# Norm spreads and decay/beta columns as rounded-pair products in a two-layer decoder step

## The chip, the cores and the metric

The kernel runs on one core of one Trainium2 chip. The metric is the device time of one execution in microseconds. Before the change three runs took 1487.74 to 1492.77 us, with a median of 1491.71.

## The reference

One inference step of a two-layer decoder trunk over T = 320 tokens (256 of a prompt, 8 sequences of 8 sampled tokens), width 1024. Each layer projects `x @ w_in` and feeds three branches (pooling, convolution, gated delta rule); then a layer norm, a feed-forward (dense in the first layer, 8 experts with 2 chosen in the second) and another layer norm. What matters here is the head of the delta branch:

```python
qkv, nb_qkv = causal_depthwise(p[..., QKV_OFF:QKV_OFF + QKV_WIDTH], buf_qkv, w_short)
qkv = jax.nn.silu(qkv)
q = l2norm(qkv[..., :DN_QK].reshape(B, T, DN_HEADS, DN_DK)) * (DN_DK ** -0.5)
k = l2norm(qkv[..., DN_QK:2 * DN_QK].reshape(B, T, DN_HEADS, DN_DK))
...
a_raw = p[..., DNA_OFF:DNA_OFF + DN_HEADS].astype(jnp.float32)
g = -jnp.exp(a_log.astype(jnp.float32)) * jax.nn.softplus(a_raw + dt_bias.astype(jnp.float32))
beta = jax.nn.sigmoid(p[..., DNB_OFF:DNB_OFF + DN_HEADS].astype(jnp.float32))
o, S_new = gated_delta_chunked(q, k, v, g, beta, S0)
```

So eight columns of `w_in` (four heads' decay, four heads' beta) are projected apart from the wide parts, and the eight inverse norms of q and k (four heads each, one row per head and tensor) have to be spread over 128 partitions to scale q and k.

## The kernel before, in words

Channels lie on the 128 partitions and the 320 tokens in the free dimension. A wide projection is cut into units of 128 output columns: a unit is eight k-steps of three products of fp32r type (`mm3`, lines 1090 to 1094), the weight remainder with the rounded input, the rounded weight with the input remainder, and rounded with rounded, so 24 products of 320 columns. ScalarE rounds a unit's weights (`head`, L676), VectorE makes their remainder `Wl` (`wrest`, L1960), TensorE multiplies, ScalarE evicts (`unit`, L694 to L698 for the first twelve units).

The order of the work is one hand-written list, `STEPS` (lines 372 to 475), which every engine walks through, each doing its own part of a step. For each of the twelve q/k/v units `u` (0 to 11) it holds, in this order: the four quarters of the unit's products (behind the second one the norm sum `ssq` of unit `u - 3`), the eviction, `qact(u - 1)` (ScalarE's tanh and square, L756 and L761; VectorE's product, L1636) and `qconv(u)` (VectorE's short convolution, L1624 and L1622). At a quarter 0 stands the rounding and the remainder of unit `u + 2`. Two more steps lie in between: `("ab", 0)`, the decay/beta columns, behind `u == 3`, and `("ab", 1)` in `u == 5`. `root` follows `u == 10`.

The columns: `eight` (L1148) multiplies the full fp32 weights `wsm`, in a window of 72 columns (`WIN`), with `X`, eight k-steps, into bank 6. ScalarE copies the result to `std` (L772). At `("ab", 1)` TensorE transposes it to tokens on partitions (`by_token`, L1160), ScalarE copies (L776), VectorE adds the bias (L1655), ScalarE makes Abs, Exp, Ln, Exp, Tanh (L779 to L783) with two table loads, VectorE goes on (L1659 to L1665) and writes the decays along (`decays_along`, L1807).

The norms: `ssq` (L1146) sums the squares with `picked(i)`, a window into the constant `pick`, so that unit `i`'s sum lands in row `i` of bank 4. ScalarE takes the root (L766), VectorE the reciprocal (L1669) into `rstd`. The products `n0` to `n7` (L1218, full fp32) spread row `i` over all partitions with the identity's column `i`, and VectorE scales q (`n0` to `n3`) or k (`n4` to `n7`) by them (L1830). In the list of products of the delta rule `n4` to `n7` stand before `kt` (L1239), which waits for the scaling of `n7`; `n0` to `n3` stand between the first steps of the triangular inverse (`t1`, `x1`, `y1`, `t2`).

Of the kernel before, what the change touches and what calls it, by code (L numbers as in the profile page):

```python
# [21 lines left out]
H = 4  # L22
# [40 lines left out]

CON = {}
_at = 0
for _n, _w in (("ident", 128), ("ones", 1), ("pick", 15), ("cum_p", 128), ("blk_p", 128), ("strict_p", 128), ("cum_s", 64),
               ("blk_s", 64), ("strict_s", 64), ("ind_p", 8), ("ind_s", 8), ("lev", 6 * 128), ("lev0t", 128),
               ("invcnt", 64), ("before", 64),
               ("upto", 128), ("slot", 128), ("tok", 3)):
    CON[_n] = (_at, _w)  # L70
    _at += _w
# [3 lines left out]
def build(nc, io):  # L75
# [8 lines left out]
    with ctx:  # L84
# [6 lines left out]
        def lay(at, *plan):  # L91
# [7 lines left out]


        (con, par, X, Xh, Xl, raw, Wh, Wl, wsm, sq, std, rstd, ab, sc, gs, tmp3, gate, posm,
         gslot, flag, warm, row, TOP) = lay(
            0, ("con", [128, NCON], f32), ("par", [128, DEPTH, NPAR], f32),
            ("X", [128, KT, T], f32),
            ("Xh", [128, KT, T], f32r), ("Xl", [128, KT, T], f32r),
# [7 lines left out]
            ("tmp3", [128, 3, 3, 4], f32),  # L113
            ("gate", [128, 3, NE + 1], f32), ("posm", [128, 3, NE + 1], f32),
            ("gslot", [128, NE], f32), ("flag", [128, 1], mybir.dt.int32), ("warm", [1, 1], f32),
            ("row", [128, NE], mybir.dt.int32))

        SQAT = sum(size(s) for s in ([1, NCON], [1, DEPTH, NPAR], [1, KT, T], [1, KT, T], [1, KT, T], [1, 3, 2, UNIT],
                                     [1, 3, UNIT], [1, 3, UNIT], [1, KT, 8]))
# [20 lines left out]
            ("yb", [128, 2, T], f32))  # L140

        gb, dec, uu, wT, vn, tt = XX, YY, XX, T1, NN, yb
        (vblk, _) = lay(E3 - size([1, 2, T]) - 4 * size([1, H, 128]), ("vblk", [128, NSEQ, 128], f32))
        (pw, _) = lay(max(E1, E2), ("pw", [128, 2, PB + SEQ], f32))
        (dh, _) = lay(max(E1, E2), ("dh", [128, 3, T], f32r))
        (dl, _) = lay(TEMP + 7 * size([1, H, 128]), ("dl", [128, 3, T], f32r))
# [48 lines left out]
        def spread(i):  # L195
            return C("ident")[:, i:i + 1].broadcast_to([128, 128])

        def P(l, name, i=0):
            o, _ = PAR[name]
            return par[:, l, o + i:o + i + 1]  # L200
# [17 lines left out]
        qc_done, qt_done, qs_done, sqr_done = sem("qc_done"), sem("qt_done"), sem("qs_done"), sem("sqr_done")  # L218
        ssq_done, nrm_root, nrm_inv = sem("ssq_done"), sem("nrm_root"), sem("nrm_inv")
        tails_done = sem("tails_done")  # L220
        ab_done, ab_copied, ab_act, ab_dve = sem("ab_done"), sem("ab_copied"), sem("ab_act"), sem("ab_dve")
        glu_done, tap_made, tap_added, z_done, d_made = sem("glu_done"), sem("tap_made"), sem("tap_added"), sem("z_done"), sem("d_made")
        ln_sum, ln_cent, ln_sq, ln_sqs = sem("ln_sum"), sem("ln_cent"), sem("ln_sq"), sem("ln_sqs")
# [153 lines left out]
        for u in range(N_QKV):  # L377
            quarters = whole(u)
            STEPS += quarters[:2] + ([("ssq", u - 3)] if 3 <= u < 11 else []) + quarters[2:3]
            STEPS += ([("ab", 1)] if u == 5 else []) + quarters[3:]  # L380
            STEPS += ([("qact", u - 1)] if u else []) + [("qconv", u)]
            STEPS += [("ab", 0)] if u == 3 else []
            STEPS += [("root", 0)] if u == 10 else []

        fill = []
# [268 lines left out]
        def _(act):  # L654
# [113 lines left out]
            def ab_part(l, stage):  # L768

                if stage == 0:  # L770
                    act.wait_ge(ab_made, l + 1)
                    act.activation(std[0:WIN, :], PS[6][0:WIN, 0:T], ACT.Copy).then_inc(ab_moved, 1)  # L772
                    return
                act.wait_ge(ab_done, l + 1)
                for t in range(3):
                    ins = act.activation(ab[0:rows(t), t, :], PS[7][0:rows(t), WIN * t:WIN * t + 8], ACT.Copy)  # L776
                ins.then_inc(ab_copied, 1)
                act.wait_ge(ab_dve, 2 * l + 1)
                link(act.activation(tmp3[:, 1, :, :], tmp3[:, 0, :, :], ACT.Abs))  # L779
                link(act.activation(tmp3[:, 1, :, :], tmp3[:, 1, :, :], ACT.Exp, scale=-1.0))  # L780
                act.activation(tmp3[:, 1, :, :], tmp3[:, 1, :, :], ACT.Ln, bias=1.0).then_inc(ab_act, 1)
                act.activation(tmp3[:, 2, 0, :], par[:, l, PAR["a_log"][0]:PAR["a_log"][0] + 4], ACT.Exp).then_inc(ab_act, 1)
                act.activation(sc[:, 1, :, :], ab[:, :, 4:8], ACT.Tanh, scale=0.5).then_inc(ab_act, 1)  # L783
# [305 lines left out]
        def _(pe):  # L1089
# [58 lines left out]
            def eight(at, bank, x_ready, made):  # L1148

                for k in range(KT):  # L1150
                    if x_ready:
                        pe.wait_ge(aff_done, x_ready + k + 1)
                    ins = pe.matmul(bank[0:WIN, 0:T], wsm[:, at + 8 * k:at + 8 * k + WIN], X[:, k, :], start=(k == 0),
                                    stop=(k == KT - 1))
                ins.then_inc(made, 1)
# [7 lines left out]
            def ab_part(l, stage):  # L1163

                if stage == 0:
                    pe.wait_ge(state_in, 48 * (l + 1))
                    eight(WAB, PS[6], shifts(l, 1) - KT if l else 0, ab_made)
                else:
                    pe.wait_ge(ab_moved, l + 1)
                    by_token(PS[7], ab_done)  # L1170
# [16 lines left out]
            def delta(l, t, name):  # L1187
# [26 lines left out]
                        if h < 2:  # L1214
                            ins.then_inc(rms_sum, 1)
                elif name[0] == "n":
                    pe.wait_ge(nrm_inv, l + 1)
                    ins = pe.matmul(b[:, 0:T], spread(int(name[1])), rstd[:, :], start=True, stop=True)  # L1218
                elif name[0] == "b":
                    pe.wait_ge(rms_inv, l + 1)  # L1220
                    ins = pe.matmul(b[:, 0:T], spread(int(name[1])), rstd[:, :], start=True, stop=True)
# [373 lines left out]
        def _(dve):  # L1595
# [56 lines left out]
            def ab_part(l):  # L1652
                a = PAR["dt"][0]
                dve.wait_ge(ab_copied, l + 1)
                dve.tensor_tensor(tmp3[:, 0, :, :], ab[:, :, 0:4], over(par[:, l, a:a + 4], 3), ALU.add).then_inc(ab_dve, 1)  # L1655
                dve.wait_ge(ab_act, 3 * l + 3)
                dve.wait_ge(ab_dve, 2 * l + 1)

                link(dve.scalar_tensor_tensor(out=tmp3[:, 1, :, :], in0=tmp3[:, 0, :, :], scalar=0.0, in1=tmp3[:, 1, :, :],  # L1659
                                              op0=ALU.max, op1=ALU.add))  # L1660
                link(dve.scalar_tensor_tensor(out=sc[:, 0, :, :], in0=tmp3[:, 1, :, :], scalar=-1.0,
                                              in1=over(tmp3[:, 2, 0, :], 3), op0=ALU.mult, op1=ALU.mult))

                link(dve.tensor_scalar(sc[:, 1, :, :], sc[:, 1, :, :], 0.5, 0.5, ALU.mult, ALU.add))
                dve.tensor_scalar(sc[:, 2, :, :], sc[:, 1, :, :], 0.5, None, ALU.mult).then_inc(ab_dve, 1)  # L1665

            def root(l):
                dve.wait_ge(nrm_root, l + 1)
                dve.reciprocal(rstd[:, :], std[:, :]).then_inc(nrm_inv, 1)  # L1669

            summed = [0]

# [128 lines left out]

            def decays_along(l, t):

                dve.wait_ge(ab_dve, 2 * l + 2)
                if t:
                    dve.wait_ge(*read(l, t - 1, "p1"))
                dve.tensor_copy(gb[:, :, :], along(sc[:, 0, t, :], 128)).then_inc(gb_made, 1)  # L1807
# [401 lines left out]
            for l in range(DEPTH):  # L2209
                for kind, x in steps_of(l):  # L2210
# [4 lines left out]
                    elif kind == "qconv":  # L2215
                        qconv(l, x)
                    elif kind == "qact":
                        qact(l, x)
                    elif kind == "glu":
                        glu(l, x)  # L2220
                    elif (kind, x) == ("ab", 1):
                        ab_part(l)
                        decays_along(l, 0)
                    elif kind == "root":
                        root(l)
                    elif kind == "pool":
                        pool(l, *x)
                    elif kind == "cnorm":
                        cnorm(l, x)
                    elif kind == "dsplit":  # L2230
                        dsplit(l, x)
                    elif kind == "csplit":
                        csplit(l)
                    elif kind == "ln":
                        ln(l, x)
                    elif kind == "delta":
                        if x == (0, "gc"):
                            if l:
                                dve.wait_ge(out_done, l * NOUT * 16)
                            dve.memset(S[:, :, :], 0.0).then_inc(s_zero, 1)  # L2240
                        delta(l, *x)
                    elif kind == "osplit":
                        osplit(l, x)
                    elif kind == "vblk":
                        vblk_of(l, x)
                    elif kind == "rest":
                        wrest(l * NU + x)
                    elif kind == "rms":
                        rms(l, x)
                    elif kind == "mix":  # L2250
                        mix(l, x)
# [19 lines left out]
def _constants():  # L2271
# [7 lines left out]

    put("ident", (i == j).astype(np.float32))  # L2280
    put("ones", np.ones((128, 1), np.float32))
    put("pick", np.tile((np.arange(15) == 7).astype(np.float32), (128, 1)))
    for p, n, c in (("p", 128, CHUNK), ("s", 64, TS)):
        a, b = i[:n], j[:, :n]
        same = a // c == b // c
# [112 lines left out]
```

## Time and profile before

| what | value |
|---|---|
| median of three runs | 1491.71 us |
| profiled execution | 1495.95 us |
| its span, first to last instruction | 1494.4 us |
| TensorE busy, share of the span | 1414.9 us, 95% |
| VectorE busy | 1112.7 us, 74% |
| ScalarE busy | 892.6 us, 60% |
| mean granted TensorE clock | 0.98 |

The span is that of one profiled execution. A busy TensorE is not TensorE at its peak, since products are pipelined and their ends are modelled: where one starts behind another, the distance of the starts is what it costs. In the timelines a row gives the start, the duration, the engine, the line, the operation with its tiles and forms, the count of merged instructions, and in brackets the idle time ahead with what ended it. PEclk is the granted clock as a share of full speed.

### The profile page before, as it was taken

What the parts mean: (1) busy time and instruction counts of PE and PEld (TensorE: products, weight loads), DVE (VectorE), ACT (ScalarE), POOL (GpSimd) and SP (SyncE); (2) the same over time, 40 slices, a digit from 0 to 9 for tenths busy, and PEclk for the clock granted to TensorE, in tenths of its full rate; (3) what the DMA queues carried; (4) which work ended last, traced back from release to release, by engine and by line L of the source; (5) the groups of instructions that cost most, each with busy time, mean ns of one, the idle gap of its engine ahead of it and who ended that gap; (6) DMA issues with size and microseconds to landing.
All of it is one profiled execution on the core that took longest, in us unless ns stands there. A gap on an engine that the chain in (4) does not pass through costs nothing.

```text
span 1494.4 us, 22817 instructions
## 1 busy us (share of the span) xinstructions
PE 1414.9 (95%) x8591; PEld 1289.5 (86%) x8591; DVE 1112.7 (74%) x1542; ACT 892.6 (60%) x1597; POOL 308.7 (21%) x295
## 2 busy tenths in 40 slices
PE   7999999999799999989999999997999999999995
PEld 7899999888699999978998998885888888888883
DVE  6888676769744354388887767696889899889984
ACT  5677786632434234256787866323687687677772
POOL 0058587001000000100486860010300000000001
PEclk9999899999999999989999999998999999999997
DMA  7332134422455355332321344225798898899880
GB/s 271 113 114 89 54 114 120 169 72 105 144 167 181 103 156 159 124 116 96 128 89 61 115 117 166 82 95 207 288 374 328 303 394 344 292 376 364 291 302 37
DMA packets 59076, 269.64 MB, mean 180 GB/s; under 512 B 9232, under 2 KB 9872, under 8 KB 50128
## 3 DMA queue, kind: packets, MB, share of 16 engines
q1 hardware_dynamic: 57552, 263.11, 49.8%
q0 software_dynamic: 1408, 4.99, 0.9%
q8 instruction: 73, 1.20, 0.3%
q14 instruction: 43, 0.35, 0.1%
HBM read 258.21 MB, written 9.86 MB: 179 GB/s over the span
## 4 chain that ended last, share of the span: by engine, by line
PE 77%; DVE 17%; issue 3%; ACT 3%; DMA 0%; DVEq 0%; POOL 0%; ACTq 0%; POOLq 0%
PE ps L1092 13%; PE ps L1094 12%; PE ps L1093 12%; PE ps L1437 7%; PE ps L1439 7%; PE ps L1438 7%; DVE ml L2099 2%; DVE Wl L1960 2%; PE ps L1266 2%; PE ps L1184 1%; PE ps L1259 1%; PE ps L1325 1%; PE ps L1309 1%; DVE kT L1622 1%; PE ps L1454 1%
## 5 line engine op out<-in xcount | busy, mean ns | idle before, releaser
L1092 PE MATMUL ps<-Xh,Wl 128*128 128x320 f32 x964 | 324.3, 336 | 22.8 <-DVE Wl L1955 8.1
L2099 DVE TENSOR_TENSOR ml<-mraw,mh 128x1408 fp32r<-128x1408 f32 (+1 forms) x216 | 307.0, 1458 | 35.5 <-ACT mh L973 35.1
L973 ACT ACTIVATE mh<-mraw 128x1408 fp32r<-128x1408 f32 (+1 forms) x216 | 267.6, 1254 | 104.0 <-PE ps L1439 81.1
L599 POOL TENSOR_TENSOR cacc<-cacc,G 128x320 f32<-128x320 f32 x240 | 260.6, 1086 | 242.3 <-ACT G L747 210.2
L1093 PE MATMUL ps<-Xl,Wh 128*128 128x320 f32 x964 | 301.4, 313 | 0.0
L1094 PE MATMUL ps<-Xh,Wh 128*128 128x320 f32 x964 | 301.4, 313 | 0.0
L1092 PEld LDWEIGHTS ps<-Xh,Wl 128*128 128x128 f32 x964 | 184.9, 192 | 31.9 <-DVE Wl L1960 9.3
L1960 DVE TENSOR_TENSOR Wl<-raw,Wh 128x1024 fp32r<-128x1024 f32 x137 | 184.4, 1349 | 12.2 <-ACT Wh L676 11.4
L1093 PEld LDWEIGHTS ps<-Xl,Wh 128*128 128x128 f32 x964 | 185.0, 192 | 3.2
L1094 PEld LDWEIGHTS ps<-Xh,Wh 128*128 128x128 f32 x964 | 184.2, 191 | 0.0
L676 ACT ACTIVATE Wh<-raw 128x1024 fp32r<-128x1024 f32 x137 | 143.6, 1050 | 33.0 <-PE ps L1094 29.1
L920 ACT ACTIVATE fh<-fraw 128x1024 fp32r<-128x1024 f32 (+1 forms) x60 | 68.3, 1144 | 125.3 <-PE ps L1094 125.1
L746 ACT ACTIVATE G<-cxp,par 128x256 f32<-128x256 f32 x240 | 120.4, 502 | 18.8 <-POOL cacc L599 17.6
L1437 PE MATMUL ps<-mh,xel 128*128 128x512 f32 x336 | 128.1, 381 | 0.7 <-issue 0.6
L1711 DVE TENSOR_TENSOR fl<-fraw,fh 128x1024 fp32r<-128x1024 f32 (+1 forms) x60 | 79.6, 1331 | 65.1 <-ACT fh L920 65.0
L1438 PE MATMUL ps<-ml,xeh 128*128 128x512 f32 x336 | 127.1, 378 | 0.0
L1439 PE MATMUL ps<-mh,xeh 128*128 128x512 f32 x336 | 127.1, 378 | 0.0
L1092 PE MATMUL ps<-Xh,fl 128*128 128x320 f32 x352 | 109.9, 312 | 9.7 <-DVE Xl L1743 5.4
L1094 PE MATMUL ps<-Xh,fh 128*128 128x320 f32 x352 | 109.1, 310 | 0.0
L1093 PE MATMUL ps<-Xl,fh 128*128 128x320 f32 x352 | 109.1, 310 | 0.0
L585 POOL TENSOR_TENSOR rstd<-acc 128x320 f32<-128x320 f32 x2 | 1.7, 873 | 395.2 <-DVE acc L2039 223.8
L747 ACT ACTIVATE G<-cxs,par 128x64 f32<-128x64 f32 x240 | 81.9, 341 | 0.0
(351 smaller groups left out, 2835.4 us busy)
## 6 DMA issues: line engine op xcount, KB each, us to landing
mraw<-w_moe SPq DMA_DIRECT2D x128, 704.0 KB, 8.2
raw<-w_mix SPq DMA_DIRECT2D x67, 1024.0 KB, 4.9
mraw<-w_moe SPq DMA_DIRECT2D x88, 512.0 KB, 4.6
fraw<-w_ffn SPq DMA_DIRECT2D x44, 512.0 KB, 3.6
fraw<-w_ffn SPq DMA_DIRECT2D x16, 704.0 KB, 4.1
Ss<-st_delta SPq DMA_DIRECT2D x2, 2048.0 KB, 9.7
o_delta_s<-Ss SPq DMA_DIRECT2D x8, 512.0 KB, 2.6
raw<-w_mix SPq DMA_DIRECT2D x4, 512.0 KB, 4.7
```

The lines of the kernel that those rows point to most:

```text
L599: pool.tensor_tensor(cacc[:, i, :], cacc[:, i, :], G[:, 20 + n % 4, :], ALU.add).then_inc(tap_added, 1)
L676: act.activation(Wh[:, n % 3, :], raw[:, b % 3, u % 2, :], ACT.Copy).then_inc(w_hi, 1)
L746: act.activation(dst[:, 0:SEQ], cxp[:, i, k:k + SEQ], f, scale=w, **kw)
L973: act.activation(mh[:, n % MS, 0:w], mraw[:, n % MRAW, 0:w], ACT.Copy).then_inc(m_hi, 1)
L1092: pe.matmul(out, wl, xh, start=start, stop=False)
L1093: pe.matmul(out, wh, xl, start=False, stop=False)
L1094: return pe.matmul(out, wh, xh, start=False, stop=stop)
L1437: pe.matmul(o, xl, mh[:, n % MS, s], start=first, stop=False)
L1438: pe.matmul(o, xh, ml[:, n % MS, s], start=False, stop=False)
L1439: ins = pe.matmul(o, xh, mh[:, n % MS, s], start=False, stop=last)
L1960: dve.tensor_tensor(Wl[:, n % 3, :], raw[:, b % 3, u % 2, :], Wh[:, n % 3, :].bitcast(f32), ALU.subtract).then_inc(w_lo, 1)
L2099: dve.tensor_tensor(ml[:, n % MS, 0:w], mraw[:, n % MRAW, 0:w], mh[:, n % MS, 0:w].bitcast(f32), ALU.subtract).then_inc(m_lo, 1)
```

## The change

The decay/beta weights are split by VectorE into rounded parts and remainders (`weight_pairs`), side by side in a tile `wpair` of 16 columns per k-step. The columns become sixteen products of fp32r type, each window with `Xl` and `Xh`; rounded part and remainder land in rows 0 to 7 and 8 to 15, and VectorE adds the two behind the transposes. The step `("ab", 0)` moves from behind `u == 3` to behind `u == 6`, `("ab", 1)` from `u == 5` to `u == 8`. The constant `pick` has a second one 32 columns on, so that the norm sums land in rows `i` and `32 + i`; behind the reciprocal VectorE makes a rounded copy `npair` and puts the remainder into rows 32 to 39. The spreads become fp32r products with `two`, which has ones in rows `i` and `32 + i`. The tiles `two`, `wpair` and `npair` are new; the last two lie over others that are free then.

```diff
-for _n, _w in (("ident", 128), ("ones", 1), ("pick", 15), ("cum_p", 128), ("blk_p", 128), ("strict_p", 128), ("cum_s", 64),
+for _n, _w in (("ident", 128), ("ones", 1), ("pick", 47), ("cum_p", 128), ("blk_p", 128), ("strict_p", 128), ("cum_s", 64),
...
+        (wpair, _) = lay(TEMP, ("wpair", [128, 16 * (KT - 1) + WIN], f32r))
+        (npair, _) = lay(TEMP - size([1, 12, NSEQ, SB]) - size([1, 12, SB]) - size([1, H, T]), ("npair", [128, T], f32r))
...
+        wcols = wpair[:, 0:16 * KT].rearrange("p (k a n) -> p k a n", a=2, n=8)
...
+        def both(i):
+            return two[:, i:i + 1].broadcast_to([128, 128])
...
-            STEPS += ([("ab", 1)] if u == 5 else []) + quarters[3:]
+            STEPS += ([("ab", 1)] if u == 8 else []) + quarters[3:]
             STEPS += ([("qact", u - 1)] if u else []) + [("qconv", u)]
-            STEPS += [("ab", 0)] if u == 3 else []
+            STEPS += [("ab", 0)] if u == 6 else []
...
-                act.wait_ge(ab_dve, 2 * l + 1)
+                act.wait_ge(ab_dve, 3 * l + 2)
...
                 if stage == 0:
-                    pe.wait_ge(state_in, 48 * (l + 1))
-                    eight(WAB, PS[6], shifts(l, 1) - KT if l else 0, ab_made)
+                    pe.wait_ge(wpair_made, l + 1)
+                    for k in range(KT):
+                        w = wpair[:, 16 * k:16 * k + WIN]
+                        pe.matmul(PS[6][0:WIN, 0:T], w, Xl[:, k, :], start=(k == 0), stop=False)
+                        ins = pe.matmul(PS[6][0:WIN, 0:T], w, Xh[:, k, :], start=False, stop=(k == KT - 1))
+                    ins.then_inc(ab_made, 1)
...
                 elif name[0] == "n":
-                    pe.wait_ge(nrm_inv, l + 1)
-                    ins = pe.matmul(b[:, 0:T], spread(int(name[1])), rstd[:, :], start=True, stop=True)
+                    pe.wait_ge(npair_made, l + 1)
+                    ins = pe.matmul(b[:, 0:T], both(int(name[1])), npair[:, :], start=True, stop=True)
...
                 dve.wait_ge(ab_copied, l + 1)
+                low = PS[7][:, 0:3 * WIN].rearrange("p (t n) -> p t n", t=3)[:, :, 8:16]
+                dve.tensor_tensor(ab[:, 0:2, :], ab[:, 0:2, :], low[:, 0:2, :], ALU.add)
+                dve.tensor_tensor(ab[0:64, 2, :], ab[0:64, 2, :], low[0:64, 2, :], ALU.add).then_inc(ab_dve, 1)
+                dve.wait_ge(ab_dve, 3 * l + 1)
...
+            def weight_pairs(l):
+
+                dve.wait_ge(state_in, 48 * (l + 1))
+                if l:
+                    dve.wait_ge(ab_made, l)
+                else:
+                    dve.wait_ge(con_in, 48)
+                    dve.tensor_tensor(two[:, :], C("ident")[:, 0:8], C("ident")[:, 32:40], ALU.add).then_inc(two_made, 1)
+                dve.memset(wpair[:, 16 * KT:].bitcast(f32), 0.0)
+                link(dve.tensor_copy(wcols[:, :, 0, :], wab[:, :, :]))
+                dve.tensor_tensor(wcols[:, :, 1, :], wab[:, :, :], wcols[:, :, 0, :].bitcast(f32), ALU.subtract)\
+                    .then_inc(wpair_made, 1)
+
             def root(l):
                 dve.wait_ge(nrm_root, l + 1)
                 dve.reciprocal(rstd[:, :], std[:, :]).then_inc(nrm_inv, 1)
+                dve.wait_ge(nrm_inv, l + 1)
+                link(dve.tensor_copy(npair[:, :], rstd[:, :]))
+                dve.tensor_tensor(npair[32:40, :], rstd[32:40, :], npair[32:40, :].bitcast(f32), ALU.subtract)\
+                    .then_inc(npair_made, 1)
...
+                    elif (kind, x) == ("ab", 0):
+                        weight_pairs(l)
                     elif (kind, x) == ("ab", 1):
...
-    put("pick", np.tile((np.arange(15) == 7).astype(np.float32), (128, 1)))
+    put("pick", np.tile((np.arange(47) % 32 == 7).astype(np.float32), (128, 1)))
```

## Rows read from the trace of the kernel before

**Rows 1.** The page, busy us (share of the span) and instructions of TensorE.

```profile
PE 1414.9 (95%) x8591; PEld 1289.5 (86%) x8591; DVE 1112.7 (74%) x1542; ACT 892.6 (60%) x1597; POOL 308.7 (21%) x295
```

**Rows 2.** Waits of TensorE, first 130 us: total us, times, longest.

```profile
PE ps L1092 <- DVE Wl L1960: 1.5, 2, 1.2
```

**Rows 3.** The chain of waits, 0 to 110 us: start, us, what.

```profile
67.11 1.16 DVE Wl L1960
```

**Rows 4.** Timeline of TensorE: transposes, norm sums of units 9 and 10, start of unit 14.

```profile
36.83 0.35 PE L1160 MATMUL ps<-con,std 72*128 72x72 f32 x3
...
49.49 0.70 PE L1146 MATMUL ps<-sq,con 128*128 128x320 f32 x2
...
53.54 0.70 PE L1146 MATMUL ps<-sq,con 128*128 128x320 f32 x2
...
68.31 0.42 PE L1092 MATMUL ps<-Xh,Wl 128*128 128x320 f32 x1 [1.21 <-DVE Wl L1960]
```

**Rows 5.** Timeline of VectorE, 25 to 81 us, first layer.

```profile
25.76 1.23 DVE L1960 TENSOR_TENSOR Wl<-raw,Wh 128x1024 fp32r<-128x1024 f32 x1
...
34.99 0.49 DVE L1636 SCALAR_TENSOR_TENSOR qT<-yb,qT 128x320 f32<-128x320 f32 x1 [2.48 <-ACT yb L756]
...
37.41 0.28 DVE L1622 SCALAR_TENSOR_TENSOR kT<-qxs,par,kT 128x64 f32<-128x64 f32 x1
...
42.58 0.17 DVE L1659 SCALAR_TENSOR_TENSOR tmp<-tmp 128x12 f32<-128x12 f32 x1 [3.67 <-ACT sc L783]
...
43.74 0.48 DVE L1636 SCALAR_TENSOR_TENSOR kT<-yb,kT 128x320 f32<-128x320 f32 x1
...
47.48 0.48 DVE L1636 SCALAR_TENSOR_TENSOR kT<-yb,kT 128x320 f32<-128x320 f32 x1
...
65.04 2.14 DVE L1669 RECIPROCAL rstd<-std 128x320 f32<-128x320 f32 x1
...
79.67 1.27 DVE L1830 SCALAR_TENSOR_TENSOR kT<-kT,ps 128x320 f32<-128x320 f32 x3
```

**Rows 6.** Timeline of TensorE: the decay/beta columns of the first layer and what follows.

```profile
25.30 4.47 PE L1153 MATMUL ps<-X,wsm 128*72 128x320 f32 x16
29.37 0.55 PE L1092 MATMUL ps<-Xh,Wl 128*128 128x320 f32 x1
29.75 0.31 PE L1093 MATMUL ps<-Xl,Wh 128*128 128x320 f32 x1
29.90 0.31 PE L1094 MATMUL ps<-Xh,Wh 128*128 128x320 f32 x1
```

**Rows 7.** Timeline of TensorE: the first spread, the second product behind it, `kt`.

```profile
75.92 0.70 PE L1218 MATMUL ps<-rstd,con 128*128 128x320 f32 x2
...
76.60 0.31 PE L1093 MATMUL ps<-Xl,Wh 128*128 128x320 f32 x1
...
81.05 0.63 PE L1239 MATMUL ps<-con,kT 128*128 128x128 f32 x4
```

**Rows 8.** Timeline of ScalarE: the eviction of unit 5 begins.

```profile
33.85 0.23 ACT L694 ACTIVATE qxs<-qh 128x24 f32<-128x24 f32 x1 [2.67 <-PE ps L1094]
```

**Rows 9.** Timelines of TensorE and VectorE in the second layer, at the columns.

```profile
664.19 4.47 PE L1153 MATMUL ps<-X,wsm 128*72 128x320 f32 x16
...
667.10 1.22 DVE L1960 TENSOR_TENSOR Wl<-raw,Wh 128x1024 fp32r<-128x1024 f32 x1
```

**Rows 10.** TensorE behind idle times; windows: us, busy of PE, PEld, DVE, ACT, POOL, PEclk, DMA share, GB/s.

```profile
185.96 0.41 PE L1092 MATMUL ps<-Xh,Wl 128*128 128x320 f32 x1 [2.39 <-DVE Wl L1960]
...
186.00:187.00 1.00, 1.00 (x7) 1.00 (x8) 1.00 (x1) 1.00 (x5) 0.86 (x2) 1.00 0.39 49
...
645.71 0.61 PE L1092 MATMUL ps<-Xh,Wl 128*128 128x320 f32 x1 [4.57 <-DVE Xl L1743]
...
650.00:652.00 2.00, 2.00 (x9) 2.00 (x8) 1.83 (x5) 1.64 (x3) 0.12 (x1) 0.51 0.00 0
652.00:654.00 2.00, 2.00 (x15) 2.00 (x15) 2.00 (x8) 0.19 (x1) 0.57 (x4) 1.00 0.52 114
```

More of the change, by code:

```diff
@@ L101, in build @@
         (con, par, X, Xh, Xl, raw, Wh, Wl, wsm, sq, std, rstd, ab, sc, gs, tmp3, gate, posm,
-         gslot, flag, warm, row, TOP) = lay(
+         gslot, flag, warm, row, two, TOP) = lay(
             0, ("con", [128, NCON], f32), ("par", [128, DEPTH, NPAR], f32),
@@ L115, in build @@
             ("gslot", [128, NE], f32), ("flag", [128, 1], mybir.dt.int32), ("warm", [1, 1], f32),
-            ("row", [128, NE], mybir.dt.int32))
+            ("row", [128, NE], mybir.dt.int32), ("two", [128, 8], f32r))
         SQAT = sum(size(s) for s in ([1, NCON], [1, DEPTH, NPAR], [1, KT, T], [1, KT, T], [1, KT, T], [1, 3, 2, UNIT],
@@ L220, in build @@
         tails_done = sem("tails_done")
+        two_made, wpair_made, npair_made = sem("two_made"), sem("wpair_made"), sem("npair_made")
         ab_done, ab_copied, ab_act, ab_dve = sem("ab_done"), sem("ab_copied"), sem("ab_act"), sem("ab_dve")
@@ L1150, in eight @@
                 for k in range(KT):
-                    if x_ready:
-                        pe.wait_ge(aff_done, x_ready + k + 1)
+                    pe.wait_ge(aff_done, x_ready + k + 1)
                     ins = pe.matmul(bank[0:WIN, 0:T], wsm[:, at + 8 * k:at + 8 * k + WIN], X[:, k, :], start=(k == 0),
@@ L1654, in ab_part @@
                 dve.wait_ge(ab_copied, l + 1)
+                low = PS[7][:, 0:3 * WIN].rearrange("p (t n) -> p t n", t=3)[:, :, 8:16]
+                dve.tensor_tensor(ab[:, 0:2, :], ab[:, 0:2, :], low[:, 0:2, :], ALU.add)
+                dve.tensor_tensor(ab[0:64, 2, :], ab[0:64, 2, :], low[0:64, 2, :], ALU.add).then_inc(ab_dve, 1)
+                dve.wait_ge(ab_dve, 3 * l + 1)
                 dve.tensor_tensor(tmp3[:, 0, :, :], ab[:, :, 0:4], over(par[:, l, a:a + 4], 3), ALU.add).then_inc(ab_dve, 1)
                 dve.wait_ge(ab_act, 3 * l + 3)
-                dve.wait_ge(ab_dve, 2 * l + 1)
+                dve.wait_ge(ab_dve, 3 * l + 2)
                 link(dve.scalar_tensor_tensor(out=tmp3[:, 1, :, :], in0=tmp3[:, 0, :, :], scalar=0.0, in1=tmp3[:, 1, :, :],
@@ L1802, in decays_along @@
             def decays_along(l, t):
-                dve.wait_ge(ab_dve, 2 * l + 2)
+                dve.wait_ge(ab_dve, 3 * l + 3)
                 if t:
```

## Prediction

> **What bounds the kernel now.** The page comes first: TensorE is busy for 95% of the span [rows 1], so time taken from it or idle time added to it counts, unless another engine sets the pace where the edit lies. All edits lie in the projection at the head of each layer (units 1 to 14, in the order of work; unit 7 is `u == 6`) and in the first products of the delta rule. The idle time of TensorE comes next [rows 2]: in the first 130 us, once it runs, it waits above all for a late remainder `Wl`. The chain of waits says who is late: it reaches the first product of unit 14 through VectorE's `Wl` [rows 3]. The timeline of TensorE gives the length of one unit with its norm sum, 53.54 - 49.49 = 4.05 us, and the wait at unit 14 [rows 4]. VectorE needs 47.48 - 43.74 = 3.74 us per unit [rows 5]. It is a little faster than TensorE, but it stands still for 3.67 us while ScalarE works through the decay chain, and the 2.1 us reciprocal follows [rows 5]; it is still late at unit 14. So TensorE bounds, with VectorE close behind, and **from the decay chain to unit 14 VectorE sets the time**.
>
> **Decay/beta columns, products.** Before: from 25.30 to 29.37, and the first product behind them runs 29.75 - 29.37 = 0.38 us where one takes 29.90 - 29.75 = 0.15 [rows 6]: 4.07 + 0.23 = 4.30 us for eight products. After: sixteen products of 320 columns at 0.147 = 2.35 us. Gain **1.95 us** per layer.
>
> **Norm spreads.** One spread and the product behind it take 76.60 - 75.92 = 0.68 us [rows 7]; less the 0.147 of that product it is 0.53. As an fp32r product it is 0.147, a gain of 0.385; eight per layer are 3.1 us. I count four. The k spreads (n4 to n7) stand before `kt`, which waits for the last k scaling: VectorE ends its three scalings at 79.67 + 1.27 = 80.94 and `kt` starts at 81.05 [rows 5, 7], and VectorE waited for none of these spreads. A faster TensorE waits there instead. The q spreads lie among products where TensorE had no idle time: 4 x 0.385 = **1.55 us** per layer; ends 0 and 3.1.
>
> Here a page differs a little from the rows. The trace has a full fp32 product at 4.30 / 8 = 0.54 us, 3.7 times an fp32r one [rows 6]. The Trainium skill, FP8 and Floating Point Precision, section TensorE Precision Notes, counts four passes for true FP32. By four times 0.147 the columns would gain 0.4 us more per layer and the four spreads 0.2, and the sum below would be 1.2 us lower; the measured rows stand in the sum.
>
> **The new wait.** `wpair` is made by VectorE at the step that stands behind `qconv(6)` in its stream, and TensorE's sixteen products stand directly behind unit 7 and wait for it. TensorE takes its products in order, so units 8 and on are queued behind that wait, and ScalarE's copy and its next rounding `head(9)` behind that. VectorE's `qconv(6)` needs unit 7 evicted, thus unit 7 finished. The same stretch for unit 5: ScalarE starts the eviction at 33.85 [rows 8], VectorE starts `qact` at 34.99 and ends the convolution at 37.41 + 0.28 = 37.69 [rows 5]: 3.84 us, which I use as it is although the start of the eviction is itself a little behind the last product. Then a memset, a copy and a subtraction of 128x64 (in the first layer also the sum `two`): operations of this size take 0.17 to 0.28 us [rows 5], three or four with one dependent step 0.4 to 1.1; I take 0.8, with the start of the product. TensorE stands idle for 3.84 + 0.8 = **4.7 us** in the first layer, where nothing covers it.
>
> In the second layer VectorE comes later to this point. Measured from the start of the column products it starts the same remainder at 667.10 - 664.19 = 2.91 us instead of 25.76 - 25.30 = 0.46 [rows 5, 6, 9]: 2.45 us behind. Before, the 4.3 us of column products right there let it catch up; now it regains 4.05 - 3.74 = 0.3 in each of three units, and 1.6 us are left: **6.3 us** idle.
>
> **The decay chain, three units later.** Before: from the transposes at 36.83 to unit 14 at 68.31 [rows 4] are 31.5 us. TensorE's own work in it is 1.1 (rest of unit 6) + 5 x 4.05 + 2 x 24 x 0.147 = 28.4, so it waits 3.05 us. After: from the transposes VectorE resumes after 43.74 - 36.83 = 6.9 us [rows 4, 5], plus 0.45 for two additions and a wait (0.17 each [rows 5], 0.3 to 0.6); two whole units, 7.5; convolution and activation of unit 11, 3.74 - 1.16 = 2.6; the reciprocal, 67.11 - 65.04 = 2.07 [rows 3, 5], plus 0.85 for the rounded copy and the remainder of the norms (two operations of 320 elements, the dearer like shape 0.49 [rows 5]; 0.6 to 1.1); the `Wl` of unit 14 to the product, 1.2. That is 21.55 us, and TensorE's own work in it 1.1 + 2 x 4.05 + 7.05 = 16.25. It waits 5.3 us, **2.2 more**, since fewer units stand between the chain and unit 14 and VectorE has more to do. The norms themselves are ready several microseconds before the first spread: that delay is free but for VectorE's time, already counted.
>
> **The clock.** After 4.57 us without work the products started again at 645.71 under a granted clock of about 0.5, the 1.2 GHz level; 9 products fit into 2 us, and 15 again from 652 on [rows 10]. After 2.39 us without work, at 185.96, the clock stayed at 1.0. From the start of the idle time (641.1) to the end of the low level are 10.9 us; less 4.7 and 6.3 of idle time, 6.2 and 4.6 us of work would run low, and lose 1 - 9/15 of it: 2.5 + 1.8 = **4.3 us** in both layers. Ends: 0, and 2.8 each if all the low stretch meets work. I take the drop, since the idle times are at and above the one that was followed by one.
>
> No DMA is added or moved, no queue of SP or POOL is passed; the constants grow by 32 columns in one early load. The waits for the states' loads move to VectorE, behind unit 7, when they have long landed: nothing.
>
> **Sum.** First layer: -1.95 + 4.7 + 2.2 = +4.95. Second layer: 1.6 more, +6.55. Clock +4.3, spreads -3.1. Together **+12.7 us**. The profiled execution took 1495.95 us (1.55 beyond its span), 4.2 above the median 1491.71, and becomes 1508.7; on the median the forecast is **1504.4**. A measurement of this kernel can tell about 0.3% (4.5 us) from no change.
>
> **Rivals.** (A) *The clock stays at its upper level.* For: no row shows an idle time alone, without slow full-fp32 products ahead of it. Against: rows 10. 12.7 - 4.3 = 8.4: 1500.1. (B) *Faster: VectorE catches up in TensorE's idle time*, and the waits of 3.05 us per layer behind the decay chain vanish; all spreads count. Per layer -1.95 + 4.7 - 3.05 - 3.1 = -3.4, second layer +1.6: -5.2, 1486.5. It decides at unit 9: VectorE would have to be more than the 3.67 us of the decay chain ahead when unit 9's third quarter ends. Against: it waits for evictions and can't run ahead of TensorE by that. (C) *Lateness is given back*: the 2.39 us wait for `Wl` at 185.96 [rows 10] disappears in both layers because VectorE there is paced by something that does not shift, and the k spreads count: 12.7 - 4.8 - 3.1 = 4.8, 1496.5. Against: VectorE had idle time, ended by TensorE, before that stretch. (D) *The change does not do what it says*, fp32r products of these operands being no cheaper: +3.9 + 3.1, 1511.4. Against: the same type and columns in every projection.
>
> **Chances.** Forecast 0.62, A 0.17, C 0.10, B 0.08, D 0.03. The forecast's own ends: 12.7 less 1.2 for the small operations and 3.1 for the k spreads is 8.4, with a full clock 4.1 (1495.8); upward 1.3 for the clock, 3.1 for no spreads, 1.2 for small operations make 18.3 (1510). The range 1496 to 1510 leaves out B, D and part of C. Faster is B, 0.08; within 0.3% half of C and the low end of A, 0.10; slower the rest, 0.82.
>
> **What would show it.** Right: a TensorE idle time of 4 to 7 us in front of the column products, ended by VectorE's `wpair`, in both layers; a low granted clock behind it; a wait of about 3 us at unit 14; column products 2.35 us long at the full clock. Wrong: an idle time under 2 us there, no wait at unit 14, or the spreads' gain seen whole at `kt`.

## The result, and the profile after the change

The changed kernel takes **1503.96 us** (median of four runs, 1501.68 to 1507.3) against 1491.1 us for the kernel before beside it (1487.74 to 1492.77): a ratio of **1.0081**, 95% interval 1.006 to 1.0102, so about 12 us slower. The forecast was 1504.4. The profiled execution took 1507.3 us, its span 1505.7 us, 11.3 more than the span before.

The page's busy row first, against [rows 1]:

```profile
PE 1410.6 (94%) x8575; PEld 1288.6 (86%) x8575; DVE 1116.8 (74%) x1557; ACT 892.5 (59%) x1597; POOL 310.9 (21%) x295
```

TensorE is busy for 4.3 us less and the span is 11.3 us longer: what was lost is idle time. The waits of TensorE in the first 130 us (total us, times, longest) say where, against [rows 2]:

```profile
PE ps L1175 <- DVE wpair L1691: 4.4, 1, 4.4
PE ps L1099 <- DVE Wl L1991: 3.3, 2, 3.0
PE ps L1228 <- ACT eg L912: 1.1, 1, 1.1
```

The timeline of TensorE shows the new wait in front of the columns, the columns themselves, and the wait at unit 14; the later rows are those of the second layer. They answer to [rows 4] and [rows 6].

```profile
41.04 0.54 PE L1175 MATMUL ps<-Xl,wpair 128*72 128x320 f32 x1 [4.38 <-DVE wpair L1691]
41.37 0.47 PE L1176 MATMUL ps<-Xh,wpair 128*72 128x320 f32 x1
...
45.37 0.47 PE L1099 MATMUL ps<-Xh,Wl 128*128 128x320 f32 x1
...
74.50 0.41 PE L1099 MATMUL ps<-Xh,Wl 128*128 128x320 f32 x1 [3.02 <-DVE Wl L1991]
...
87.24 0.63 PE L1249 MATMUL ps<-con,kT 128*128 128x128 f32 x4 [0.33 <-DVE kT L1861]
...
685.90 0.54 PE L1175 MATMUL ps<-Xl,wpair 128*72 128x320 f32 x1 [5.50 <-DVE wpair L1691]
...
719.47 0.64 PE L1099 MATMUL ps<-Xh,Wl 128*128 128x320 f32 x1 [3.02 <-DVE Wl L1991]
```

The sixteen products last from 41.04 to 45.37, 4.33 us or 0.27 each: as long as the eight fp32 products before (4.30). The granted clock says why. Each row is a window of two microseconds: its length, the busy times of PE, PEld, DVE, ACT and POOL, then the granted clock, the DMA share and GB/s.

```profile
36.00:38.00 2.00, 0.66 (x5) 0.39 (x3) 1.77 (x4) 1.11 (x6) 0.00 (x0) 1.00 0.87 369
38.00:40.00 2.00, 0.00 (x0) 0.00 (x0) 2.00 (x8) 0.47 (x1) 0.00 (x0) 0.80 0.00 0
40.00:42.00 2.00, 0.96 (x4) 0.89 (x5) 0.95 (x6) 0.00 (x0) 0.00 (x0) 0.50 0.00 0
42.00:44.00 2.00, 2.00 (x9) 1.82 (x8) 0.00 (x0) 0.00 (x0) 0.00 (x0) 0.50 0.00 0
44.00:46.00 2.00, 2.00 (x9) 1.87 (x9) 0.00 (x0) 0.39 (x2) 0.00 (x0) 0.50 0.00 0
46.00:48.00 2.00, 2.00 (x14) 1.84 (x13) 0.97 (x1) 1.00 (x2) 0.00 (x0) 0.99 0.00 0
...
688.00:690.00 2.00, 2.00 (x10) 1.76 (x9) 0.00 (x0) 0.00 (x0) 0.00 (x0) 0.50 0.00 0
...
720.00:722.00 2.00, 2.00 (x9) 2.00 (x8) 2.00 (x8) 0.00 (x0) 0.00 (x0) 0.50 0.79 180
722.00:724.00 2.00, 2.00 (x9) 2.00 (x9) 1.00 (x3) 1.95 (x5) 0.00 (x0) 0.50 0.82 344
724.00:726.00 2.00, 2.00 (x15) 2.00 (x13) 1.90 (x2) 0.80 (x1) 0.00 (x0) 0.68 0.00 0
```

While TensorE stands, the clock falls to its lower level, 1.2 GHz, and the whole of the column products runs there, in the second layer too (688 to 690 us). The last three rows are the second layer behind the 3.02 us wait at unit 14; the first layer's wait of the same length was not followed by a fall.

VectorE's timeline shows who made TensorE wait, and at the end the work in front of unit 14, against [rows 3] and [rows 5]:

```profile
40.25 0.28 DVE L1632 SCALAR_TENSOR_TENSOR kT<-qxs,par,kT 128x64 f32<-128x64 f32 x1
40.45 0.16 DVE L1688 TENSOR_TENSOR two<-con 128x8 fp32r<-128x8 f32 x1
40.57 0.10 DVE L1689 MEMSET wpair<- 128x56 f32 x1
40.59 0.13 DVE L1690 CAST wpair<-wsm 128x64 fp32r<-128x64 f32 x1
40.76 0.23 DVE L1691 TENSOR_TENSOR wpair<-wsm,wpair 128x64 fp32r<-128x64 f32 x1
47.03 1.23 DVE L1991 TENSOR_TENSOR Wl<-raw,Wh 128x1024 fp32r<-128x1024 f32 x1 [6.05 <-ACT Wh L683]
...
70.18 2.14 DVE L1696 RECIPROCAL rstd<-std 128x320 f32<-128x320 f32 x1
72.35 0.33 DVE L1698 CAST npair<-rstd 128x320 fp32r<-128x320 f32 x1
72.71 0.48 DVE L1699 TENSOR_TENSOR npair<-rstd,npair 8x320 fp32r<-8x320 f32 x1
73.22 1.23 DVE L1991 TENSOR_TENSOR Wl<-raw,Wh 128x1024 fp32r<-128x1024 f32 x1
```

The pair itself is cheap (40.45 to 40.99); it is late because it stands behind the short convolution of the unit that TensorE has just finished. Then the delay goes round: TensorE's columns hold up ScalarE's rounding, and VectorE waits 6.05 us for that.

By stages (starts of the same products in both profiles), the longer time divides so, 11.4 us in all. Up to `kt` is what the pairs, the columns and the chain touch; the q spreads lie in the stage behind it.

| stage | after less before, us |
|---|---|
| start to the first product | -0.4 |
| layer 1 to `kt` | +6.6 |
| layer 1, `kt` to the dense feed-forward (q spreads) | -1.2 |
| dense feed-forward | -0.7 |
| layer 2 to `kt` | +8.9 |
| layer 2, `kt` to the experts' router (q spreads) | -1.1 |
| experts, end | -0.7 |

### The profile page after: what moved, and what is told of

Read it like the earlier page. It is cut to its first block and busy times, and to the rows that moved or that the text cites. A ratio compares the mean times of both kernels' runs of the same rounds, so it can differ in the third digit from the quotient of the medians.

```text
span 1505.7 us, 22799 instructions
## 1 busy us (share of the span) xinstructions
PE 1410.6 (94%) x8575; PEld 1288.6 (86%) x8575; DVE 1116.8 (74%) x1557; ACT 892.5 (59%) x1597; POOL 310.9 (21%) x295
```

## The experiments

**Theory 1**: the loss is the wait for the late pair and what follows it (the lower clock, the later decay chain). **Rivals**: the later place of the decay chain, or the added VectorE work, is the loss by itself; the products give less than taken.

**1. The pairs made two units earlier**, behind the convolution of unit 5, all else as in the changed kernel.

```diff
             STEPS += [("ab", 0)] if u == 6 else []
+            STEPS += [("wp", 0)] if u == 4 else []
...
-                    elif (kind, x) == ("ab", 0):
+                    elif kind == "wp":
                         weight_pairs(l)
```

> The changed kernel with one part undone: VectorE makes the column pairs behind the fifth unit's convolution, two units earlier; the products stay behind unit 7 and the decay chain in unit 9. Theory 1 (TensorE's wait behind unit 7 and the low clock after it are the loss): the idle time in front of the column products (4.4 us in the first layer, 5.5 in the second) and the low clock there (2.3 and 2.4 us) vanish, the wait at unit 14 stays about 3 us; 1504 - 14.5 = about 1489.5, ratio to before 0.996 to 1.002. Theory 2 (the later decay chain is the loss, the idle time at the columns only comes out of a wait further on): no gain of more than 4 us, ratio 1.005 or more.

Measured: 1487.79 us, ratio **0.9971** [0.995, 0.9992]. The timeline of TensorE at the columns and at unit 14:

```profile
37.06 0.31 PE L1176 MATMUL ps<-Xl,wpair 128*72 128x320 f32 x1
37.21 0.31 PE L1177 MATMUL ps<-Xh,wpair 128*72 128x320 f32 x1
...
68.21 0.63 PE L1100 MATMUL ps<-Xh,Wl 128*128 128x320 f32 x1 [3.01 <-DVE Wl L1992]
```

No idle time in front, a product every 0.15 us, and the wait at unit 14 unchanged at 3.01. Two lines in the order of the work turn 0.8% slower into 0.3% faster: 1.1% of 1491 are 16 us, by the intervals 10 to 23, and the two waits (9.9 us) with the lower clock behind them (about 4 us, experiment 4) come to 14. Theory 1 holds: the later chain and the wait of 3 us at unit 14 are still there, and the loss is gone.

That this kernel is also 0.3% faster than the kernel before is less well explained. In its profile the stages up to `kt` are 0.2 and 0.7 us longer than before and the q spreads give 1.2 and 1.1, 1.4 us in all; the other 6.3 of the 7.7 us between the two spans lie in stages that the edit does not touch. 2.9 of them are one stretch in which the profile of the kernel before (like that of the changed kernel) has the lower clock for ten microseconds, and this one for three. One window of it, from the kernel before:

```profile
148.00:150.00 2.00, 2.00 (x10) 2.00 (x10) 0.44 (x2) 1.04 (x4) 0.00 (x0) 0.50 0.49 74
```

**2. Pairs, columns and chain early**: the pairs behind unit 3, the columns behind unit 5, the chain in unit 6. The edit is shown against experiment 1.

```diff
-            STEPS += ([("ab", 1)] if u == 8 else []) + quarters[3:]
+            STEPS += ([("ab", 1)] if u == 5 else []) + quarters[3:]
...
-            STEPS += [("ab", 0)] if u == 6 else []
-            STEPS += [("wp", 0)] if u == 4 else []
+            STEPS += [("ab", 0)] if u == 4 else []
+            STEPS += [("wp", 0)] if u == 2 else []
```

> All new products, but with the pairs made behind the third unit's convolution, the column products behind unit 5 and the decay chain in unit 6, where it stood before. Theory 1: no idle time in front of the columns; per layer the columns give 1.95 us, the q spreads 1.2, VectorE's added work of about 1.3 us comes back as wait at unit 14 or in front of kt: about -3.7 us against before, ratio 0.995 to 0.999. Theory 2: the same, since it puts the chain back. A theory 3 (VectorE's added operations alone, wherever they stand, cost more than the products give): ratio 1.002 or more.

Measured: 1486.58 us, **0.9968** [0.9952, 0.9984]. The wait at unit 14 falls to 2.29:

```profile
65.56 0.41 PE L1100 MATMUL ps<-Xh,Wl 128*128 128x320 f32 x1 [2.29 <-DVE Wl L1992]
```

0.72 us less per layer than in 1 would be 0.1% in all, less than the intervals tell apart. Here the stages that the edit touches are 5.3 us shorter than in the kernel before (1.8 and 1.1 up to `kt`, the first 20 us left out, and 1.2 twice by the q spreads), and the medians are 5.6 apart. So with columns and chain early, too, the gain shows where the edit lies.

**3. The move alone**: the kernel before, with its eight fp32 products and the decay chain moved to the new places.

```diff
-            STEPS += ([("ab", 1)] if u == 5 else []) + quarters[3:]
+            STEPS += ([("ab", 1)] if u == 8 else []) + quarters[3:]
...
-            STEPS += [("ab", 0)] if u == 3 else []
+            STEPS += [("ab", 0)] if u == 6 else []
```

> The kernel before with nothing but the two steps moved: full fp32 columns behind unit 7, decay chain in unit 9; no pairs, so no wait for VectorE. Theory 1: the move alone costs about 1 us per layer at unit 14, +2 us, ratio 1.000 to 1.003, and no idle time in front of the columns. Theory 2: the move carries the loss, ratio 1.006 to 1.010.

Measured: 1500.17 us, **1.0043** [1.0019, 1.0066], more than expected. The wait at unit 14 is 1.96 us in both layers instead of 1.21, close to the expected size; experiments 7 and 9 take up the rest. In this profile itself the rest stands in low-clock stretches: 1.2 us behind unit 14 in the second layer, and 4.6 us more than before in ten microseconds at the lower clock from 784 us on.

```profile
68.71 0.41 PE L1092 MATMUL ps<-Xh,Wl 128*128 128x320 f32 x1 [1.96 <-DVE Wl L1960]
```

**4. The wait filled with work**: the changed kernel with 26 products into a free bank, whose result is not read, in front of the wait for the pair.

```diff
+                    for i in range(26):
+                        pe.matmul(PS[5][:, 0:T], Xh[:, 0, 0:128], Xh[:, 0, :], start=True, stop=True)
                     pe.wait_ge(wpair_made, l + 1)
```

> The changed kernel with 26 idle products of the common form (one rounded input tile with itself, into an unused bank, result not read) ahead of TensorE's wait for the pairs, some 3.8 us of the 4.4 and 5.5 us it waits anyway. Theory 1 with the clock as its own term: the column products then run at the full clock (2.35 us instead of 4.33), unit 14 comes 2 to 2.5 us earlier in each layer, about 1499.5, ratio 1.004 to 1.007. If the low clock did not come from the idle time, or its loss were covered by VectorE: the products still at half speed or the time unchanged, ratio 1.0075 or more.

Measured: 1500.25 us, **1.0052** [1.003, 1.0075], within the expectation. Its timeline and windows at the columns:

```profile
41.46 0.37 PE L1177 MATMUL ps<-Xl,wpair 128*72 128x320 f32 x1 [0.94 <-DVE wpair L1693]
...
43.84 0.31 PE L1099 MATMUL ps<-Xh,Wl 128*128 128x320 f32 x1
```

```profile
40.00:42.00 2.00, 1.06 (x8) 0.79 (x7) 1.37 (x8) 0.00 (x0) 0.00 (x0) 1.00 0.00 0
42.00:44.00 2.00, 2.00 (x16) 1.96 (x15) 0.00 (x0) 0.00 (x0) 0.00 (x0) 1.00 0.03 8
```

With TensorE kept at work the clock stays at 1.00, and the columns take 43.84 - 41.46 = 2.38 us instead of 4.33. The pair comes no earlier, so the wait still costs its time; the clock's own price is 2 us per layer. (The difference of the two ratios, 0.0029 or 4.3 us, is the predicted term, but the two intervals overlap, and other stages differ too.)

**5. The spreads alone**: the kernel before with the norm pairs and the fp32r spreads, the columns as they were.

```diff
+                dve.wait_ge(nrm_inv, l + 1)
+                link(dve.tensor_copy(npair[:, :], rstd[:, :]))
+                dve.tensor_tensor(npair[32:40, :], rstd[32:40, :], npair[32:40, :].bitcast(f32), ALU.subtract)\
+                    .then_inc(npair_made, 1)
...
-                    ins = pe.matmul(b[:, 0:T], spread(int(name[1])), rstd[:, :], start=True, stop=True)
+                    ins = pe.matmul(b[:, 0:T], both(int(name[1])), npair[:, :], start=True, stop=True)
```

> The kernel before with only the spreads changed: fp32r products of the norm pairs, pairs made behind the reciprocal; columns and decay chain as before. Theory 1: VectorE's 0.8 us for the pairs makes the wait at unit 14 about 2.1 us long instead of 1.2, the k spreads give nothing (kt starts 12.7 us or later behind the start of unit 14, as before), the q spreads give 1.2 us: -0.3 us per layer, ratio 0.997 to 1.003. If the k spreads counted as well: about -2 us per layer, ratio 0.995 to 0.997, with kt 1.5 us earlier behind unit 14.

Measured: 1489.76 us, **0.9989** [0.9973, 1.0004]: no difference that can be told. Unit 14 shows what it pays:

```profile
68.17 0.42 PE L1097 MATMUL ps<-Xh,Wl 128*128 128x320 f32 x1 [2.35 <-DVE Wl L1972]
```

2.35 us instead of 1.21: the pair of the norms costs VectorE 1.1 us per layer in front of unit 14, and the q spreads give 1.2 us back behind `kt`.

**6. The columns alone**: the changed kernel with fp32 spreads and no norm pairs: both hunks of 5 are taken back, and the second is shown.

```diff
-                    ins = pe.matmul(b[:, 0:T], both(int(name[1])), npair[:, :], start=True, stop=True)
+                    ins = pe.matmul(b[:, 0:T], spread(int(name[1])), rstd[:, :], start=True, stop=True)
```

> The changed kernel with the spreads put back: full fp32 products of the reciprocal, no norm pairs. Theory 1: the idle time in front of the columns stays at 4.4 and 5.5 us with the low clock behind it, the wait at unit 14 shortens from 3.0 to about 2.2 us, the q spreads' 1.2 us per layer are lost: near the changed kernel, about 1504.5, ratio 1.006 to 1.011. A rival by which the new spreads carry the loss: ratio 1.003 or less.

Measured: 1505.45 us, **1.0087** [1.006, 1.0114]. The whole loss is in the columns' part, and the wait at unit 14 splits: 1.97 us with the late chain, 3.02 with the norm pairs as well. The third row is a norm sum in the second layer, and the fourth the same in experiment 3: the two additions of the pair's parts cost 0.25 us there and nothing at unit 14 (1.97 against 1.96).

```profile
41.23 0.54 PE L1175 MATMUL ps<-Xl,wpair 128*72 128x320 f32 x1 [4.37 <-DVE wpair L1691]
...
73.76 0.61 PE L1099 MATMUL ps<-Xh,Wl 128*128 128x320 f32 x1 [1.97 <-DVE Wl L1987]
...
703.52 0.81 PE L1153 MATMUL ps<-sq,con 128*128 128x320 f32 x2 [1.12 <-ACT sq L768]
```

```profile
692.28 0.81 PE L1146 MATMUL ps<-sq,con 128*128 128x320 f32 x2 [0.87 <-ACT sq L761]
```

**7. The move with the wait at unit 14 filled**: 3, and eleven products whose result is not read in front of unit 14. In the profile of 3 that wait was followed by the lower clock in the second layer; if this explained the excess, it would go.

```diff
                 hi, lo = Wh[:, n % 3, :], Wl[:, n % 3, :]
+                if u == 13 and p == 0:
+                    for i in range(11):
+                        pe.matmul(PS[5][:, 0:T], Xh[:, 0, 0:128], Xh[:, 0, :], start=True, stop=True)
```

> The kernel with nothing but the two steps moved, plus 11 idle products (1.6 us, into an unused bank, result not read) ahead of TensorE's wait at unit 14, which was 1.96 us there. What is open: the move alone measured 1.0043 where about 1.0015 was expected; its profile shows 0.8 and 1.5 us up to unit 14 and a low clock behind the wait of 1.96 us in the second layer. If that low clock is the difference, it does not come and the ratio falls to 0.999 to 1.003. If the move costs in another way, the ratio stays at 1.003 to 1.007.

Measured: 1498.76 us, **1.0040** [1.0027, 1.0053]. The explanation falls: the low stretch behind unit 14 is gone and the ratio stays. Against the kernel before, two kinds of stage are longer. From the first norm sum to unit 14 it is 0.97 and 1.50 us, 2.5 in all, as with a delayed chain. And the dense feed-forward, 400 us behind the first layer's edit and untouched by it, takes 4.3 us more. The waits of TensorE there, 500 to 520 us, first of this kernel, then of the kernel before:

```profile
PE ps L1094 <- issue: 2.2, 1, 2.2
PE ps L1092 <- issue: 1.5, 1, 1.5
```

```profile
PE ps L1092 <- DVE acc L2039: 1.4, 1, 1.4
PE ps L1092 <- issue: 0.7, 1, 0.7
```

"Issue" is time in which the engine waits for nothing that the profile shows. The two waits together grew from 2.1 us (1.39 and 0.68; the profile puts the first on VectorE) to 3.8 (1.55 and 2.25), and the lower clock follows:

```profile
512.00:514.00 2.00, 0.45 (x2) 0.45 (x2) 0.00 (x0) 0.00 (x0) 0.00 (x0) 0.66 0.59 127
514.00:516.00 2.00, 2.00 (x9) 2.00 (x9) 0.00 (x0) 0.00 (x0) 0.00 (x0) 0.50 0.36 143
```

**8. The root moved too**: 2, and the reciprocal with its pair behind the remainder of unit 14 in VectorE's stream.

```diff
-            STEPS += quarters[:2] + ([("ssq", u - 3)] if 3 <= u < 11 else []) + quarters[2:3]
+            STEPS += quarters[:2] + ([("root", 0)] if u == 11 else []) + ([("ssq", u - 3)] if 3 <= u < 11 else []) + quarters[2:3]
...
-            STEPS += [("root", 0)] if u == 10 else []
...
+                    if t == 0:
+                        pe.wait_ge(nrm_root, l + 1)
```

> All new products with early pairs and early decay chain (0.9968 in the run before), and root, reciprocal and norm pairs moved from behind unit 11's convolution to behind the remainder of unit 14, so that the first product of unit 14 no longer waits for them (2.3 us of idle time there). Theory 1: the wait at unit 14 falls below 0.5 us; since VectorE's work up to the k scalings is the same, 1 to 2 us of it come back as idle time in front of kt; about 0 to -3 us against the version without it, ratio 0.994 to 0.997. If kt did not depend on VectorE: -4 us or more, ratio under 0.994.

Measured: 1486.23 us, **0.9962** [0.9948, 0.9976], the lowest of all, 5 us under the kernel before, though hardly apart from 2. The first product of unit 14 no longer waits, as expected; the lateness moved on:

```profile
70.39 0.41 PE L1099 MATMUL ps<-Xh,Wl 128*128 128x320 f32 x1 [1.85 <-DVE Wl L1993]
76.19 0.41 PE L1228 MATMUL ps<-npair,two 128*128 128x320 f32 x1 [1.59 <-ACT eg L912]
```

The wait comes at the first product of the next unit instead, and a spread now waits 1.59 us for ScalarE's `eg`.

**9. A delay alone**: the kernel before with nothing moved, and seventeen such products in front of unit 14 (the edit of 7 with 17 for 11).

> The kernel before, with nothing moved, and seventeen idle products (2.5 us, their result is not read) in front of unit 14 in both layers, where TensorE waits 1.2 us anyway: everything behind is 1.3 us later per layer, 2.6 us in all, about what the move with its wait filled delayed unit 14 in its profile (0.97 and 1.50 us). Theory 1 (the move costs what it delays TensorE and nothing else; what the ratio of 1.0040 shows beyond these 2.5 us comes from low-clock stretches further on, which come and go when everything behind is shifted): a ratio of 1.003 to 1.005 here too. Rival (the move costs something of its own beyond the delay, that the profiles do not show): a shift alone gives 2.6 of 1491 us, a ratio of 1.0010 to 1.0025.

Measured: 1493.1 us, **1.0013** [0.9997, 1.0028]: below what Theory 1 expected (1.003 to 1.005), and the rival's number. But its profile shows that the rival's reason is not the only one. From the first norm sum to the products behind the start of unit 14 the layers are 1.0 us longer each, 0.7 at `kt`, and the dense feed-forward is 2.5 us **shorter** than before: there TensorE has no wait above 0.4 us between 500 and 520 us. The queue of the DMA that the profile calls instruction, over the whole span, reads in the kernel before and in this one:

```profile
q8 instruction: 73, 1.20, 0.3%
```

```profile
q8 instruction: 66, 1.08, 0.3%
```

These are seven packets fewer. From 505 to 520 us the queue moved three in the kernel before and three in 7, and none here. Of the eleven profiles, only this one and that of experiment 4 have 66 packets, and only these two have no stall at this place; the other nine have 73, and TensorE stands there for 1.2 to 3.8 us. The Trainium skill, Runtime: NRT & Kernel Launch, section Instruction fetch mechanics, says that each engine's sequencer fetches its program over its own DMA queue in blocks of 16 KiB, mostly hidden, and that a jump to a block not yet there stalls it; the size agrees (1.20 MB in 73 packets, 16.4 KB each), and the counts suggest that here it was not all hidden. 7's profile has 2.5 us of delay and 4.3 in the feed-forward, 9's 1.4 and -2.5: 7.9 us apart in these stages (7.2 in the spans, 1498.1 and 1490.9), more than the 4 us by which the two ratios differ (0.0027), so these ratios need no hidden cost of the move. That the packets cause the stall, and that the added products bring it by where they put later code in memory, is read from these counts and not tried by itself. Nor do medians and one profile each settle every microsecond: a further cost of the move of one or two stays open.

## Why the prediction was right, by its steps

**The new wait.** Taken 4.7 and 6.3 us, measured 4.38 and 5.50. The way was as described: eviction, activation, convolution, pair. The four small operations with the start of the product took 41.04 - 40.45 = 0.59 us, not 0.8, and in the second layer VectorE had caught up by 0.5 us more than I allowed. Experiment 1 shows the wait, with the lower clock behind it, to be the loss.

**The columns.** At the full clock, in experiment 4, the sixteen products take 2.38 us: the 2.35 of the forecast, and 3.7 times less per product than full fp32. In the changed kernel they never ran at it, which is the clock's term.

**The clock.** Predicted 2.5 and 1.8 us. The low level held from the middle of the wait to 46 us in the first layer, and from near the end of the wait to about 691 in the second. Against 2.38 the columns lost 2.0 us in the first, the products behind them a little more. That a fall would come was the right choice, by the row of 4.57 us without work [rows 10].

**The decay chain and unit 14.** Predicted 2.2 us more per layer; the wait named in [rows 4] went from 1.21 to 3.02, and the one in front of a norm sum from 0.86 to 1.12, together 2.07. Experiments 3, 5 and 6 split it: 0.75 for the later chain (the forecast's sum without VectorE's added work gives 0.95), 0.25 for the two additions (predicted 0.45), 1.1 for the norms' copy and remainder (predicted 0.85; the `Wl` behind the reciprocal starts 73.22 - 70.18 = 3.04 us after it, before 2.07 [rows 3, 5]). So the larger part comes from VectorE's added work, not from the move, as in the forecast; that the single terms are off by 0.2 each and the sum by 0.1 only is chance. The forecast's absolute waits, 3.05 us before and 5.3 after, are 0.7 and 0.9 above what the rows show (0.86, 0.27 and 1.21; 1.12, 0.27 and 3.02); only their difference enters the sum.

**The spreads.** No gain of the k spreads: `kt` starts 87.24 - 74.50 = 12.74 us behind unit 14, before 81.05 - 68.31 = 12.74 [rows 4, 7]. The q spreads gave 1.2 and 1.1 us instead of 1.55, since a product behind them began to wait for VectorE.

**What the sum missed.** The second layer's wait of 3.02 us at unit 14 was followed by the lower clock from 719 to 725 us: 0.9 us of that was left at `kt`. With the waits smaller by 0.3 and 0.8 us than taken, and the feed-forward and the experts 1.4 us shorter, for reasons outside the change, the errors nearly cancel: 11.4 us in the profiles, against 12.7. It is luck, too, that both profiles hold ten microseconds at the lower clock in the first layer, from 147 and from 152 us on, where the experiments' profiles have three or none. The agreement to half a microsecond in the medians is therefore partly luck; the signs and the order of the terms are not. Of the rivals, A (a full clock) is refuted by the windows, B and C by the waits at unit 14 (3.02, and at 190.99 us still 2.38, in [rows 10] 2.39), D by the 2.38 us of experiment 4.

## What to carry to other kernels

A product made cheaper by an operand that another engine must first prepare is worth what the operand's place in that engine's stream allows: here the same edit is 0.8% slower with the pair made behind the unit that TensorE has just finished, and with it made two units earlier that loss is gone (0.3% faster than before, of which the edited stages show 0.1%). Ask of each new wait on the engine that bounds what must have ended on the other engine before its operand is begun, and add the clock that the engine loses while it stands. Where a measured difference is larger than the stages that were edited explain, compare the untouched stages too, before inventing a cost of the edit, or a gain.

## What the runs showed of the hardware that was not expected

- **The length of a wait does not decide alone whether the clock falls.** The wait of 2.38 us before the same product of a later unit was followed by the full clock in the changed kernel and by the lower level in experiment 4. Windows from 192 and from 186 us, two kernels:

```profile
192.00:194.00 2.00, 2.00 (x16) 2.00 (x16) 1.97 (x4) 1.08 (x4) 1.86 (x2) 1.00 0.90 283
```

```profile
186.00:188.00 2.00, 2.00 (x10) 2.00 (x9) 1.97 (x4) 0.99 (x3) 1.86 (x2) 0.53 0.80 319
```

  Such falls come and go from profile to profile: in the kernel before a wait of 0.91 us at 146 us stood ahead of ten microseconds at 0.5 that the profile of experiment 3, with a wait of the same length there, does not have. With one profile of each kernel it is not shown whether the kernel or the single execution decides. The executions of one kernel do differ: of the kernel before, a run of 1489.07 us had a mean granted clock of 0.984, one of 1498.39 us 0.979.
- **TensorE stands for 0 to 3.8 us in the middle of the dense feed-forward**, from the same product on, in kernels that differ only elsewhere, and the instruction queue moves packets at that time in the nine that stand and not in the two that don't.
